# Expert pairs of a mixture: scatter and gather placed between the up products instead of behind them

**Trace summary.** How to read it: one execution, slowest core, us unless ns; L and a number is a source line. 1 busy time by engine, 2 the same in 40 slices (tenths; PEclk the granted TensorE clock), 3 DMA queues, 4 the chain that set the end, 5 groups by cost and what they waited for, 6 DMA issues and landing times.

```text
span 2279.5 us, 30879 instructions
## 1 busy us (share of the span) xinstructions
PE 2239.6 (98%) x12834; PEld 1541.2 (68%) x12834; DVE 1255.5 (55%) x2302; ACT 429.6 (19%) x866; POOL 53.2 (2%) x77
## 2 busy tenths in 40 slices
PE   7999999999999999999999999999999999999998
PEld 5778854444433458848967778848865986787873
DVE  2798432111111156668666866667666765667675
ACT  1123321111111111101322221102110132322110
POOL 1000100000000010000000000000000000000000
PEclk9999999999999999999999999999999999999999
DMA  9656579999999975444331545436544432245541
GB/s 404 262 222 246 223 221 360 422 422 422 422 422 422 422 258 174 158 166 167 112 139 40 185 137 169 171 106 222 173 160 166 158 137 95 76 148 176 166 174 48
DMA packets 176007, 499.86 MB, mean 219 GB/s; under 512 B 6905, under 2 KB 99337, under 8 KB 146065
## 3 DMA queue, kind: packets, MB, share of 16 engines
q1 hardware_dynamic: 171920, 481.23, 56.2%
q0 software_dynamic: 3824, 16.43, 2.3%
q10 hardware_dynamic: 144, 0.52, 0.1%
HBM read 491.34 MB, written 6.82 MB: 219 GB/s over the span
## 4 chain that ended last, share of the span: by engine, by line
PE 89%; DMA 8%; DVE 1%; issue 1%; ACT 0%; SPq 0%; POOL 0%; POOLq 0%; DVEq 0%
PE bank L2313 22%; PE bank L2361 11%; PE bank L1468 7%; DMA ring<-in_w 7%; PE bank L898 6%; PE bank L2426 6%; PE bank L1505 3%; PE bank L2536 2%; PE bank L2850 2%; PE bank L2668 2%; PE bank L2921 2%; PE bank L2530 2%; PE bank L1452 2%; PE bank L1489 2%; PE bank L888 1%; PE bank L1002 1%
## 5 line engine op out<-in xcount | busy, mean ns | idle before, releaser
L2313 PE MATMUL bank<-Tw,Sx 128*128 128x256 f32 x1032 | 229.9, 379 | 0.0
L2313 PEld LDWEIGHTS bank<-Tw,Sx 128*128 128x128 f32 x1032 | 193.0, 190 | 24.6
L2313 PE MATMUL bank<-ring,xT 128*128 128x256 f32 x688 | 155.8, 379 | 0.3 <-DVE Tw L3268 0.3
L2313 PEld LDWEIGHTS bank<-ring,xT 128*128 128x128 f32 x688 | 130.4, 190 | 18.7 <-DVE Tw L3268 0.7
L898 PE MATMUL bank<-xT,ring 128*128 128x256 f32 x640 | 141.8, 380 | 0.0
L898 PEld LDWEIGHTS bank<-xT,ring 128*128 128x128 f32 x640 | 120.7, 190 | 19.0 <-issue 3.3
L1812 DVE TENSOR_TENSOR sg<-sg,bank 128x512 f32<-128x512 f32 x16 | 11.0, 687 | 202.7 <-PE bank L1468 202.7
L1468 PE MATMUL bank<-ring,xg 128*64 128x512 f32 x512 | 113.9, 593 | 5.1 <-DMA ring<-in_w 5.1
L1505 PE MATMUL bank<-ring,hTg 128*64 128x512 f32 x512 | 113.4, 595 | 0.0
L1468 PE MATMUL bank<-more,xg 128*64 128x512 f32 x512 | 112.6, 592 | 0.0
L3338 DVE TENSOR_TENSOR whole<-bank,part 128x256 f32<-128x256 f32 (+1 forms) x133 | 57.5, 432 | 98.6 <-PE bank L2313 97.4
(11 more groups left out here) (628 smaller groups left out, 3833.7 us busy)
## 6 DMA issues: line engine op xcount, KB each, us to landing
ring<-in_w SPq DMA_DIRECT2D x128, 1024.0 KB, 17.4
ring<-in_ffn_w_in SPq DMA_DIRECT2D x88, 1024.0 KB, 7.7
ring<-in_first_pieces SPq DMA_DIRECT2D x33, 2048.0 KB, 12.2
more<-in_w SPq DMA_DIRECT2D x64, 1024.0 KB, 17.2
ring<-in_ffn_w_out SPq DMA_DIRECT2D x20, 2048.0 KB, 8.0
ring<-in_w_mix_in SPq DMA_DIRECT2D x12, 2048.0 KB, 7.8
ring<-in_xattn_w_kv SPq DMA_DIRECT2D x8, 2048.0 KB, 8.1
ring<-in_w_mix_out SPq DMA_DIRECT2D x4, 2048.0 KB, 10.1
```

Source lines behind the costliest of these rows:

```text
L2313: last = nc.tensor.matmul(bank[BANK_OF[name]][:, 0:SEQ], lhs(k), rhs(k), start=(k == 0), stop=(k == 3))
```

**Old kernel.**

| what | value |
|---|---|
| time, median of 3 runs | 2280.52 us (2279.96 to 2280.99) |
| the profiled execution's own time | 2281.26 us |
| its span | 2279.5 us |
| granted TensorE clock, mean over the span | 0.997 |
| busy: PE, PEld, DVE, ACT, POOL | 98%, 68%, 55%, 19%, 2% |
| slices 8 to 14 of 40 (about 399 to 798 us): moved by DMA | 422 GB/s in each |
| the same slices: PE busy, in tenths | 9 in each |
| weight pieces of the experts (`ring`, `more` from `in_w`) | 192 of 1024 KB, 17.4 and 17.2 us from issue to landing |

**Computes.**

```python
def hierarchical_moe(h, w_rg, b_rg, w_re, b_re, w1, w3, w2):
    t = h.reshape(B * S, D)
    ...
    comb = jnp.einsum("tk,tke->te", w, jax.nn.one_hot(eid, N_EXPERTS, dtype=jnp.float32))
    y = jnp.zeros((B * S, D), jnp.float32)
    for e in range(N_EXPERTS):
        hid = jax.nn.silu(t @ w1[e]) * (t @ w3[e])
        y = y + comb[:, e:e + 1] * (hid @ w2[e]).astype(jnp.float32)
    return y.astype(h.dtype).reshape(B, S, D)
```

**Patch.** The scatter of the pair before is cut in its four (token tile, half) parts: one behind the first quarter of the up products, two behind the second, and the last one behind the turn of the hidden values. The first half of the next gather goes behind the third quarter; the second half stays behind the fourth. The wait for `ye` moves ahead of the second quarter, and so does the wait for the turned one-hot matrix. The turn of the weighted one-hot matrix becomes a function of its own behind the last scatter part. In `down`, the wait for VectorE's half of the gathered rows moves from ahead of all products to ahead of the first one that writes bank 1. Behind the loop, the scatter's first part waits for the first half of `ye` alone.

```diff
         def tensor_gathered(pe):
-            def gather(n):
-
-                pe.wait_ge(hot_ready, n + 1)
-                for half in range(2):
+            def gather(n, halves=range(2)):
+
+                if halves[0] == 0:
+                    pe.wait_ge(hot_ready, n + 1)
+                for half in halves:
...
-            def up(n):
+            def up(n, q):
 
                 pe.wait_ge(xg_act, n + 1)
                 pe.wait_ge(xg_dve, n + 1)
+                par = (q + 1) % 2
                 for m in range(2):
-                    if m == 1:
-
-                        pe.wait_ge(whotT_ready, n + 1)
                     for half in range(2):
+                        if (m, half) == (0, 1):
+                            pe.wait_ge(whotT_ready, n + 1)
+                            pe.wait_ge(ye_dve, 2 * n + 2)
+                            scatter(par, ((0, 0),))
+                        elif (m, half) == (1, 0):
+                            scatter(par, ((0, 1), (1, 0)))
+                        elif (m, half) == (1, 1):
+                            gather(n + 1, range(0, 1))
                         pe.wait_ge(moe_full[2 * m + half], n * 32 + 32)
...
                 last.then_inc(hT_psum, 1)
+
+            def turn_weights(n):
                 pe.wait_ge(whot_ready, n + 1)
...
-            def scatter(par, stop=False):
-                for t in range(NT):
-                    for half in range(2):
-                        last = nc.tensor.matmul(bank[4 + 2 * t + half][:, :], whotT[:, par, t * P:(t + 1) * P],
-                                                ye[:, half, :], start=False, stop=stop)
-                    if stop and t == 0:
-                        last.then_inc(scattered, 1)
-                last.then_inc(scattered, 1)
+            def scatter(par, parts, stop=False):
+                for t, half in parts:
+                    last = nc.tensor.matmul(bank[4 + 2 * t + half][:, :], whotT[:, par, t * P:(t + 1) * P],
+                                            ye[:, half, :], start=False, stop=stop)
+                if parts[-1] == (1, 1) or (stop and parts[-1] == (0, 1)):
+                    last.then_inc(scattered, 1)
 
             def down(n):
 
                 pe.wait_ge(hT_ready, n + 1)
                 pe.wait_ge(xg_act, n + 2)
-                pe.wait_ge(xg_dve, n + 2)
...
                     for half in range(2):
+                        if (c, half) == (0, 1):
+                            pe.wait_ge(xg_dve, n + 2)
...
                     n = i * 2 + q
-                    up(n)
-
-                    pe.wait_ge(ye_dve, 2 * n + 2)
-                    gather(n + 1)
+                    up(n, q)
+                    gather(n + 1, range(1, 2))
                     turn(n)
-                    scatter((q + 1) % 2)
+                    scatter((q + 1) % 2, ((1, 1),))
+                    turn_weights(n)
                     down(n)
             pe.wait_ge(whotT_ready, PAIRS + 1)
+            last_pair = (PAIRS + 1) % 2
+            pe.wait_ge(ye_dve, 2 * PAIRS + 1)
+            scatter(last_pair, ((0, 0),), stop=True)
             pe.wait_ge(ye_dve, 2 * PAIRS + 2)
-            scatter((PAIRS + 1) % 2, stop=True)
+            scatter(last_pair, ((0, 1),), stop=True)
+            scatter(last_pair, ((1, 0), (1, 1)), stop=True)
```

**After the run.** New time over old: 1.0043, so close to no change.

The changed kernel takes 2291.26 us against 2280.76 us of the kernel before on the same chip: ratio 1.0043, 95% interval 1.0031 to 1.0054, so slower by about 10 us: the medians lie 10.5 us apart, the ratio makes it 9.8 (2280.76 x 0.0043), and the expert stage of the two profiles, below, 9.66. The prediction had the sign and most of the mechanism, but 4.9 us as the size, and the time lies outside its range. The profiled execution took 2290.97 us with a span of 2289.2 us.

The account below looks back on a forecast made before the run. TensorE's own work, 29.41 us a pair against 29.80 for transfers, was to set the end thanks to its head start. Round trips +12.0, waits -6.35 and last scatter -0.69 were summed to +4.9 us: 2285.3 us, range 2281.5 to 2288.5.

Parts of the forecast that it names:

- The bounds: Expert stage before the change: TensorE's 28.66 us per pair binds until about 648 us, then weight transfers at 29.80; waits worth 6.35 us.
- That the extra switches turn the gain into a loss, since TensorE's own work then sets the end: Expert pairs: three added round trips each, +12.0 us; TensorE's head start lasts all 16 pairs; slower had chance 0.54.
- The size of a round trip: TensorE between 64-column and 128-column products: 0.10 + 0.10 + 0.05 = 0.25 us, one per pair before, four after.
- 3 x 0.15 at the up quarters: Three added round trips per pair: 0.10 us leaving the 64-column form and 0.05 us entering it, at up quarters.
- 3 x 0.10 behind the wide visits: Three added round trips per pair: 0.10 us each on leaving the 128-column form of scatter or gather.
- The three terms, 12.0 - 6.35 - 0.69: Expert stage: added round trips +12.0 us, removed weight waits -6.35, earlier last scatter -0.69; sum written as +4.9 us.
- The last scatter: Behind the last pair: the scatter no longer waits for the second half of ye, -0.69 us.
- VectorE and ScalarE stay hidden: Expert pairs: enough TensorE work stays between each product and its reader to hide ScalarE and VectorE.
- The strongest way to the other side: Expert stage: short switches cost nothing, only transfers bind, time 2275.9 us; faster by over 0.2% had chance 0.08.

**Why the prediction was right in its sign and wrong in its size.**

**Main cause.** The change makes TensorE go four times per expert pair, instead of once, from products with 64-column tiles (up, down) to products with 128-column tiles (gather, scatter, turns) and back. Each round trip costs 0.35 us on top of the streaming of its products. A pair takes 29.70 us instead of 28.66, over 16 pairs +16.6 us. Shown from both sides: with nothing moved and three round trips put into the old scatter, a pair took 29.72 us and the kernel 2291.66 (ratio 1.0045, 1.0029 to 1.0062), as slow as the changed kernel with 2291.26; with the changed order kept, but the three scatter parts between the quarters written in the 64-column form, a pair took 29.00 us and the kernel 2279.57 (ratio 0.9989, 0.9980 to 0.9999), a little faster than before.

**The bounds: right.** The prediction held that the kernel before is bound by TensorE (28.66 us for a pair) until about 648 us, then by the weight transfers (29.80 us), and that all waits are worth 6.35 us. After the change no wait for weights is left, and the length of the expert stage adds up with that number: 16.6 - 6.35 - 0.59 = 9.7 us against 9.66 measured (486.24 us after, 476.58 before).

**That the extra switches turn the gain into a loss, since TensorE's own work then sets the end: right.** The chain that ended last has 1% DMA after, 8% before. An up quarter that is followed by a scatter part in 128-column tiles took 3.53 us, and 3.43 when that part was written in 64-column tiles; 0.10 us are lost behind the last product of a wide visit too. The Trainium skill, page "TensorEngine Tiling (Array Packing)", section "Tiling Modes", says that changing the tiling mode drains TensorE; the trace agrees with a cost there, the 0.10 us behind the last product of either form. By the same rule a visit in the neighbours' own form needs no drain; the trace agrees, with quarters of 3.43 us on either side of a narrow scatter part.

**The size of a round trip: wrong, and the step that failed.** The prediction put it at 0.10 us on leaving the narrow (64-column) form, 0.10 on leaving the wide (128-column) one and 0.05 on entering the narrow one, 0.25 us in all, read from the one round trip of the kernel before; it is 0.35. What was missed is the entry into the wide form, 0.10 us, which the sum had at nothing. The first wide products behind up products wait for their weights: the loads had stopped 0.81 us earlier, and the first wide one starts only with its product, at 416.10 us.

```profile
412.52 0.20 PEld L1475 LDWEIGHTS bank<-more,xg 128*64 128x64 f32 x4 [0.76 <-issue]
413.00 0.14 PEld L1475 LDWEIGHTS bank<-more,xg 128*64 128x64 f32 x2 [0.29 <-issue]
413.43 0.14 PEld L1475 LDWEIGHTS bank<-more,xg 128*64 128x64 f32 x2 [0.28 <-issue]
...
416.10 0.30 PEld L1497 LDWEIGHTS bank<-ye,whotT 128*128 128x128 f32 x2 [0.81 <-issue]
416.64 0.19 PEld L1497 LDWEIGHTS bank<-ye,whotT 128*128 128x128 f32 x1 [0.24 <-issue]
417.07 0.19 PEld L1497 LDWEIGHTS bank<-ye,whotT 128*128 128x128 f32 x1 [0.24 <-issue]
```

(timeline of PE's weight loads in the kernel after: the return to up products at 412.52 us, and the scatter parts behind the second quarter at 416.10). The third wide load comes 0.54 us after the first two, the fourth 0.43 us after that, which is the pace of the products: 0.11 us more behind the switch. That the late load is the reason for this loss is read from these rows; no run changed the loads alone. In the kernel before the one entry into the wide form was into 32 short gather products, whose own pace wasn't known, so 0.10 of their 3.67 us passed for streaming; a scatter entered from wide products, 3.53 us, told only the exit. Term by term, for a pair: the sum had 3 x 0.15 at the up quarters (measured 0.44) and 3 x 0.10 behind the wide visits (measured the same), and nothing at their entries, which are 0.21 at the two scatter visits and about 0.1 at the split gather: 0.75 predicted, 1.04 measured. Sixteen pairs make 4.6 us of the difference. The three terms, 12.0 - 6.35 - 0.69, add up to 4.96 and not to the 4.9 written, and 2280.52 + 4.96 is 2285.5 and not 2285.3; against 4.96 the stage was 4.7 us longer, and the round trips are nearly all of that.

The Trainium skill, page "TensorE: Matmul & The Clock Gate", section "LDWEIGHTS (loading the stationary operand)", puts a load at its columns / 1.2 ns. As an estimate from that page, a load that nothing hides costs 0.107 us with 128 columns and 0.053 with 64. What the switches add in the trace agrees: 0.11 us (0.54 instead of 0.43) at the first wide product, 0.05 us (413.00 - 412.52 = 0.48 instead of 0.43) at the first narrow pair. The records of the loads themselves are longer, 0.19 us with 128 columns and 0.14 with 64, each about 0.08 us above the estimate; for how long a load is on record these measured times count.

**The last scatter: right.** The sum had -0.69 us for starting it with the first half of `ye` (the result of the down products), and it gave -0.59.

**VectorE and ScalarE stay hidden: right.** In all 16 pairs TensorE waits for them nowhere; its first wait for one of them is the 0.89 us ahead of the last scatter.

**The strongest way to the other side** was that short switches cost nothing, and that the change then gains 4.6 us. With the moved scatter parts in 64-column form, so that two of the three added round trips were gone, the expert stage was 1.35 us shorter than before; with the moved half of the gather in that form too, and all three gone, it was 1.68 us shorter and the kernel took 2279.17 us. So that sum was too high as well: a pair then took 28.61 us of TensorE and the weights bound again, but they came 2.8 us later than worked out from the kernel before, of which 0.6 us are explained by bytes moved later and 2.2 us stay open.

**What to carry to other kernels.**

Count the changes of tile form on TensorE before moving work into gaps: here a visit of a single scatter product, which streams for 0.86 us, cost 0.35 us in entry and exit. Move such work in one visit, or write it in the tile form of its neighbours; 64-column products in pairs streamed as fast here as 128-column ones. And read a switch's price from all four of its edges: the exit and the entry of each form, each from a long and regular run of products, not from short ones whose own pace isn't known.

A wait that is removed gives back only what the other limit leaves: here TensorE's 28.66 us and the transfers' 29.80 us for a pair were so close that 1.04 us on TensorE turned 6.35 us of removed waits into a loss of 9.7.

**What the runs showed of the hardware that I had not expected.**

- A change from 64-column to 128-column tiles and back costs 0.35 us: 0.10 behind the last product of either form, 0.10 at the first wide one, 0.05 at the first narrow pair. The sum was the same for switches put into the old scatter with 256 columns of data (a pair 1.06 us longer for three) and for switches between up products with 512 (1.04).
- Two 64-column products with 512 columns of data (two MATMUL instructions each) take 0.86 us together, as one 128-column product does, and 32 narrow gather instructions take 1.75 us where 16 wide ones, entered from wide products, take 1.77 (1.87 less the 0.10 on leaving): the narrow form costs nothing in streaming. The 0.115 us apiece read from the kernel before had the entry in it.
- Ahead of the expert stage the two profiles differ by 2.0 us, where the change does nothing. From 97 to 107 us the granted clock was 0.66 before and 0.83 after, as these windows show (us, PE busy, PEld, DVE, ACT, POOL, PEclk, DMA share, GB/s), the kernel before first; as an estimate, 0.17 of 10 us is 1.7 of the 2.0:

```profile
97.00:107.00 10.00, 10.00 (x27) 5.31 (x26) 8.49 (x15) 0.22 (x1) 0.00 (x0) 0.66 0.84 329
```

```profile
97.00:107.00 10.00, 10.00 (x31) 5.48 (x31) 8.63 (x15) 0.37 (x1) 0.00 (x0) 0.83 0.86 336
```

  The stage begins 2.01 us earlier after the change, and behind it 2.05 us are lost again, in code that the change left as it was. So a difference of one or two microseconds between whole executions of this kernel says little, and the length of the stage was compared instead.
